# One block of sums, a bf16 spread of the root, an earlier first input and a ranked schedule in a two-layer decoder trunk on eight cores

## The edit

Five things change. The 32 matmuls that sum the squares of a norm are recorded as one operation, not as four. Constants in the root are folded otherwise; it still takes eight VectorE operations. The float32 root is split by bit masks, which differ by partition, into three bf16 parts in the partitions 0, 1 and 2 of each group of 32, with three VectorE operations; the spread is then a bf16 matmul whose selector adds three rows. The transfers of the first two tiles' input are issued ahead of all others on SyncE's queue, those of stream 1 after stream 0's, and the weights from the third piece on wait until stream 0's input has landed. In the schedule, among operations with the same rounded start, TensorE takes those outside the FFN bodies first, the other engines those of the FFN bodies.

```diff
-RS_C = 0.703952253
+RS_C = 0.5 * 0.703952253
...
-CLS = False
+RANK_PE = (0, 1)
+RANK_EV = (1, 0)
...
+FIRST_W = 2
...
-                    key = (round(st * QUANT), o.cls, -pr) if CLS else (round(st * QUANT), -pr)
+                    key = (round(st * QUANT), RANK_PE[o.kind] if e == "pe" else RANK_EV[o.kind], -pr)
...
+        for j in range(3):
+            E.put("dve", lambda e, j=j: e.tensor_reduce(
+                out=ROWS[:, j:j + 1], in_=IDENT[:, :].rearrange("p (g r) -> p g r", r=32)[:, :, j], axis=AX.X,
+                op=ALU.add), ["IDENT"], ["ROWS"])
+        rt = 1.0
+        if SPLIT:
+            E.put("dve", lambda e: e.tensor_reduce(
+                out=KEYS, in_=IDENT[:, :].rearrange("p (g r) -> p g r", r=32)[:, :, 0:3], axis=AX.X, op=ALU.add),
+                ["IDENT"], [("BIG", 0, 0)])
+            E.put("dve", lambda e: e.tensor_scalar(out=SEL[:, :], in0=KEYS, scalar1=rt, scalar2=None, op0=ALU.mult),
+                  [("BIG", 0, 0)], ["SEL"])
+            E.put("dve", lambda e: e.memset(KEEP[:, 0:1], -1), [], ["KEEP"])
+            E.put("dve", lambda e: e.memset(KEEP[:, 1:2], -256), [], ["KEEP"])
+            for j, (hi, lo) in ((0, (-65536, 0)), (1, (-256, -65536))):
+                for c, v in ((0, hi), (1, lo)):
+                    E.put("dve", lambda e, c=c, v=v: e.memset(ROWI[:, 0:1], v), [], [("BIG", 0, 1)])
+                    E.put("dve", lambda e, j=j, c=c: e.copy_predicated(
+                        KEEP[:, c:c + 1], ROWS[:, j:j + 1].bitcast(I32), ROWI[:, 0:1]),
+                        ["ROWS", ("BIG", 0, 1)], ["KEEP"])
...
         def rstd(s, src, name, eps):
 
             b1 = nb(s)
-            for q in range(4):
-                def fn(e, q=q):
-                    ins = None
-                    for kc in (2 * q, 2 * q + 1):
-                        for g in range(4):
-                            ins = nc.tensor.matmul(PS[b1][32 * g:32 * g + 32, 0:128], lhsT=ONES[:, 0:32],
-                                                   rhs=src[:, kc, g * 128:(g + 1) * 128], start=(kc == 0),
-                                                   stop=(kc == 7), tile_position=(0, 32 * g))
-                    return ins
-                rec.add("pe", fn, [(name, s, 2 * q), (name, s, 2 * q + 1), "ONES"], [("PS", b1)], occ=0.12,
-                        lat=0.12 + MM_TAIL)
+
+            def fn(e):
+                ins = None
+                for kc in range(NCH):
+                    for g in range(4):
+                        ins = nc.tensor.matmul(PS[b1][32 * g:32 * g + 32, 0:128], lhsT=ONES[:, 0:32],
+                                               rhs=src[:, kc, g * 128:(g + 1) * 128], start=(kc == 0), stop=(kc == 7),
+                                               tile_position=(0, 32 * g))
+                return ins
+            rec.add("pe", fn, rows(name, s) + ["ONES"], [("PS", b1)], occ=0.65, lat=0.65 + MM_TAIL)
             V, Y, Z = (NR[s][:, i, :] for i in range(3))
             rV, rY, rZ = (("NR", s, i) for i in range(3))
-            sm = 0.24
-            dve(lambda e: e.tensor_scalar(out=V, in0=PS[b1][:, 0:128], scalar1=1.0 / D, scalar2=eps, op0=ALU.mult,
-                                          op1=ALU.add), [("PS", b1)], [rV], sm)
-            dve(lambda e: e.tensor_scalar(out=Y.bitcast(I32), in0=V.bitcast(I32), scalar1=-0.5, scalar2=RS_MAGIC,
-                                          op0=ALU.mult, op1=ALU.add), [rV], [rY], sm)
-            dve(lambda e: e.tensor_tensor(out=Z, in0=Y, in1=Y, op=ALU.mult), [rY], [rZ], sm)
-            dve(lambda e: e.tensor_tensor(out=Z, in0=Z, in1=V, op=ALU.mult), [rZ, rV], [rZ], sm)
-            dve(lambda e: e.scalar_tensor_tensor(out=Y, in0=Z, scalar=-RS_A, in1=Y, op0=ALU.add, op1=ALU.mult),
-                [rZ, rY], [rY], sm)
-            dve(lambda e: e.scalar_tensor_tensor(out=Z, in0=Y, scalar=RS_C * RS_C, in1=Y, op0=ALU.mult, op1=ALU.mult),
-                [rY], [rZ], sm)
-            dve(lambda e: e.tensor_tensor(out=Z, in0=Z, in1=V, op=ALU.mult), [rZ, rV], [rZ], sm)
-            dve(lambda e: e.scalar_tensor_tensor(out=Y, in0=Z, scalar=-3.0, in1=Y, op0=ALU.add, op1=ALU.mult),
-                [rZ, rY], [rY], sm)
+            sm = 0.285
+            if ROOT == "newton":
+                dve(lambda e: e.tensor_scalar(out=V, in0=PS[b1][:, 0:128], scalar1=1.0 / D, scalar2=eps, op0=ALU.mult,
+                                              op1=ALU.add), [("PS", b1)], [rV], sm)
+                dve(lambda e: e.tensor_scalar(out=Y.bitcast(I32), in0=V.bitcast(I32), scalar1=-0.5, scalar2=RS_MAGIC,
+                                              op0=ALU.mult, op1=ALU.add), [rV], [rY], 0.224)
+                dve(lambda e: e.scalar_tensor_tensor(out=Z, in0=Y, scalar=RS_C, in1=Y, op0=ALU.mult, op1=ALU.mult),
+                    [rY], [rZ], sm)
+                dve(lambda e: e.tensor_tensor(out=Z, in0=Z, in1=V, op=ALU.mult), [rZ, rV], [rZ], sm)
+                dve(lambda e: e.scalar_tensor_tensor(out=Y, in0=Z, scalar=-RS_C * RS_A, in1=Y, op0=ALU.add,
+                                                     op1=ALU.mult), [rZ, rY], [rY], sm)
+                dve(lambda e: e.scalar_tensor_tensor(out=Z, in0=Y, scalar=4.0, in1=Y, op0=ALU.mult, op1=ALU.mult),
+                    [rY], [rZ], sm)
+                dve(lambda e: e.tensor_tensor(out=Z, in0=Z, in1=V, op=ALU.mult), [rZ, rV], [rZ], sm)
+                dve(lambda e: e.scalar_tensor_tensor(out=Y, in0=Z, scalar=-3.0, in1=Y, op0=ALU.add, op1=ALU.mult),
+                    [rZ, rY], [rY], sm)
...
+            if SPLIT:
+                Yi, Zi, Vi = Y.bitcast(I32), Z.bitcast(I32), V.bitcast(I32)
+                dve(lambda e: e.tensor_scalar(out=Zi, in0=Yi, scalar1=KEEP[:, 0:1], scalar2=None,
+                                              op0=ALU.bitwise_and), [rY], [rZ], 0.24)
+                dve(lambda e: e.tensor_scalar(out=Vi, in0=Yi, scalar1=KEEP[:, 1:2], scalar2=None,
+                                              op0=ALU.bitwise_and), [rY], [rV], 0.24)
+                YB = Y.bitcast(BF16)[:, 0:128]
+                dve(lambda e: e.tensor_tensor(out=YB, in0=Z, in1=V, op=ALU.subtract), [rZ, rV], [rY], sm)
             b2 = nb(s)
 
             def bc(e):
                 ins = None
                 for g in range(4):
-                    ins = nc.tensor.matmul(PS[b2][:, g * 128:(g + 1) * 128], lhsT=SEL[:, g:g + 1].broadcast_to([128, 128]), rhs=Y, start=True,
-                                           stop=True)
+                    ins = nc.tensor.matmul(PS[b2][:, g * 128:(g + 1) * 128],
+                                           lhsT=SEL[:, g:g + 1].broadcast_to([128, 128]),
+                                           rhs=(YB if SPLIT else Y), start=True, stop=True)
                 return ins
-            rec.add("pe", bc, [rY, "SEL"], [("PS", b2)], occ=0.95, lat=0.95 + MM_TAIL)
+            rec.add("pe", bc, [rY, "SEL"], [("PS", b2)], occ=0.33 if SPLIT else 1.05,
+                    lat=(0.33 if SPLIT else 1.05) + MM_TAIL)
             return b2
...
+            rec.kind = 1
             for j in range(NFF):
                 if early and j == 12:
+                    rec.kind = 0
                     early_stats(s)
+                    rec.kind = 1
...
             if early:
+                rec.kind = 0
                 early_xn(s, NF + (int(stages[0][3]) * 2 + 0) * 8)
+            rec.kind = 1
             for i in range(NCH):
...
+            rec.kind = 0
             norm_out(s, CG, gout, presq, final, 4.0 * EPS if SILU == "tanh" else EPS)
...
+        for s in range(min(NS, ntiles)):
+            rec.cur = s
+            for i in range(NCH):
+                dma("sp", isem[s][i], X[s][:, i, :], xT3[:, i, s * T:(s + 1) * T],
+                    [("X", s - 1, NCH - 1)] if s else [], [("X", s, i)], lat=12.0)
         for k in range(ntiles):
             s = rec.cur = k % NS
-            if k < NS:
-                for i in range(NCH):
-                    dma("sp", isem[s][i], X[s][:, i, :], xT3[:, i, k * T:(k + 1) * T], [], [("X", s, i)])
             sq_ready[s] = False
...
+                if i == FIRST_W:
+                    E.wait("pool", isem[0][NCH - 1], 16)
...
+        for o in order:
+            if o.en == "sp":
+                E.put(o.en, o.fn, o.reads, o.writes, dsem=o.dsem)
         issue()
         for o in order:
+            if o.en == "sp":
+                continue
```

More of the change, by code:

```diff
@@ L31 @@
 QUANT = 16
-CLS = False
+RANK_PE = (0, 1)
+RANK_EV = (1, 0)
 SILU = "tanh"
 HW = True
-LRUT = True
-NARROW = True
+ROOT = "newton"
+SPLIT = True
+ATT2 = False
 STORE_LAG = 4
+FIRST_W = 2
 NF, NM, BIN, CW, CB, BA, BI, LAM, BO, BQ, BK, AO, NPV = 0, 64, 96, 112, 144, 152, 160, 168, 176, 184, 192, 200, 208
@@ L66 @@
     __slots__ = ("i", "s", "en", "fn", "reads", "writes", "occ", "lat", "tab", "piece", "dsem", "preds", "nsucc",
-                 "prio", "cls", "end", "done", "succs")
+                 "prio", "cls", "kind", "end", "done", "succs")
 class Recorder:
@@ L78, in __init__ @@
```

(30 more changed lines are left out.)

## The program it belongs to

```python
# x: (8, 4096, 1024) float32; D_FF = 2816; two layers
def rms_norm(x, g):
    return x * rsqrt(mean(x * x, axis=-1) + 1e-6) * g

def swiglu(x, w_gate, w_up, w_down):
    return (silu(x @ w_gate) * (x @ w_up)) @ w_down

for layer in range(2):
    f = swiglu(rms_norm(h, ...), w_gate[layer, 0], w_up[layer, 0], w_down[layer, 0])
    h = h + 0.5 * rms_norm(f, ...)
    hn = rms_norm(h, ...)
    m = rglru_mixer(hn, ...) if layer == 0 else swa_sink_attention(hn, ...)   # recurrence; window of 128 keys
    h = h + rms_norm(m, ...)
    f = swiglu(rms_norm(h, ...), w_gate[layer, 1], w_up[layer, 1], w_down[layer, 1])
    h = h + 0.5 * rms_norm(f, ...)
```

## Where the time went without the edit

| what | before |
|---|---|
| time, median of 3 runs | 5283.59 us (5279.61 to 5420.65) |
| the profiled execution's own time | 5289.41 us |
| its span on the slowest core | 5288.1 us |
| TensorE matmul busy | 4880.1 us (92%) |
| VectorE busy | 2575.0 us (49%) |
| ScalarE busy | 2116.6 us (40%) |
| GpSimd busy | 212.5 us (4%) |
| TensorE in the chain that ended last | 81% |
| transfer engines, share from 0 to 40 us and from 40 to 132 us | 0.79 and 0.86 |
| transfer engines, share from 132 to 1000 us, and then by the thousand | 0.73, 0.56, 0.44, 0.43, 0.41 |
| TensorE busy from 132 to 1000 us | 750.33 of 868.00 us |

### Its profile

The page is one execution under the profiler, slowest core; times in us unless marked ns, Lnnn a source line. Parts: engine busy times, 40 slices in busy tenths (PEclk is TensorE's granted clock), DMA queues, the critical chain, the costliest instruction groups (busy, mean ns, idle before and its releaser), DMA issues.

```text
span 5288.1 us, 85181 instructions; the slowest of 8 cores (5253.8 to 5288.1 us)
## 1 busy us (share of the span) xinstructions
PE 4880.1 (92%) x26944; PEld 2300.7 (44%) x26944; DVE 2575.0 (49%) x5287; ACT 2116.6 (40%) x4207; POOL 212.5 (4%) x361
## 2 busy tenths in 40 slices
PE   5798799999999989899999989999999998989978
PEld 2343344545444434454544434454544443445443
DVE  2353443655356363656445455355545535355542
ACT  1251522625344261444526244263534426244351
POOL 1000000011000000000000000000000000000000
PEclk9999899999999999999999999999999999999989
DMA  8868786389445433343545443425443534433334
GB/s 188 192 172 202 168 200 170 117 213 216 156 147 155 139 127 136 108 147 132 165 149 161 139 135 118 142 100 171 131 160 135 168 128 136 138 116 125 132 107 116
DMA packets 250584, 787.45 MB, mean 149 GB/s; under 512 B 28592, under 2 KB 28848, under 8 KB 250160
## 3 DMA queue, kind: packets, MB, share of 16 engines
q1 hardware_dynamic: 206496, 654.58, 37.0%
q0 software_dynamic: 43664, 127.42, 13.5%
HBM read 748.34 MB, written 114.82 MB: 163 GB/s over the span
## 4 chain that ended last, share of the span: by engine, by line
PE 81%; DVE 7%; DMA 5%; issue 5%; ACT 1%; SPq 0%; DVEq 0%; POOL 0%; ACTq 0%; POOLq 0%
PE psall L431 77%; DVE X L529 2%; PE psall L493 2%; DMA W<-wdn 2%; DMA W<-wgu 1%; PE psall L466 1%; DVE FB L527 1%; PE psall L861 1%; DMA W<-bdn 1%; ACT FB L439 1%; DVE BIG L761 1%; DMA W<-wmix 1%; DVE BIG L614 0%; DVE SG L611 0%; DMA X<-xT 0%
## 5 line engine op out<-in xcount | busy, mean ns | idle before, releaser
L431 PE MATMUL psall<-XN,W 128*128 128x512 bf16 x12864 | 3019.1, 383 | 151.3 <-DVE HST L732 31.2
L431 PEld LDWEIGHTS psall<-XN,W 128*128 128x128 bf16 x12864 | 1230.9, 99 | 1613.1 <-issue 275.9
L431 PE MATMUL psall<-BIG,W 128*128 128x512 bf16 x5632 | 1309.3, 382 | 54.0 <-DMA W<-wdn 39.1
L439 ACT ACTIVATE SG<-psall 128x512 f32<-128x512 f32 x704 | 419.3, 598 | 1561.7 <-PE psall L431 1312.5
L614 DVE TENSOR_TENSOR BIG<-SG,psall 128x512 bf16<-128x512 f32 x704 | 477.1, 683 | 827.6 <-PE psall L431 823.6
L431 PEld LDWEIGHTS psall<-BIG,W 128*128 128x128 bf16 x5632 | 546.8, 98 | 715.5 <-issue 96.4
L611 DVE SCALAR_TENSOR_TENSOR SG<-SG,psall 128x512 f32<-128x512 f32 x704 | 478.4, 684 | 667.8 <-ACT SG L439 352.0
L439 ACT ACTIVATE FB<-psall 128x512 f32<-128x512 f32 (+1 forms) x384 | 282.9, 742 | 497.9 <-PE psall L431 487.4
L439 ACT ACTIVATE SQ<-X 128x512 bf16<-128x512 f32 x336 | 207.9, 630 | 213.1 <-DVE X L529 162.4
L512 DVE SCALAR_TENSOR_TENSOR XN<-X,PV,psall 128x512 bf16<-128x512 f32 x336 | 228.7, 741 | 125.2 <-PE psall L493 124.9
L814 DVE TENSOR_REDUCE ST<-psall 128x1 f32<-128x512 f32 x256 | 169.4, 686 | 242.9 <-PE psall L431 241.8
(11 more groups left out here) (96 smaller groups left out, 3025.2 us busy)
## 6 DMA issues: line engine op xcount, KB each, us to landing
W<-bgu SPq DMA_DIRECT2D x616, 512.0 KB, 4.6
W<-bdn SPq DMA_DIRECT2D x448, 352.0 KB, 4.2
W<-bmix SPq DMA_DIRECT2D x147, 512.0 KB, 4.9
W<-wgu POOLq DMA_DIRECT2D x88, 512.0 KB, 11.6
bgu<-W SPq DMA_DIRECT2D x88, 512.0 KB, 11.0
W<-wdn POOLq DMA_DIRECT2D x64, 352.0 KB, 10.9
bdn<-W SPq DMA_DIRECT2D x64, 352.0 KB, 8.1
outT<-X POOLq DMA_DIRECT2D x64, 256.0 KB, 5.3
```

The lines of the kernel that those rows point to most:

```text
L431: ins = nc.tensor.matmul(out_ap, lhsT=la, rhs=ra, start=(start and i == 0), stop=(stop and i == n - 1))
L439: rec.add("act", lambda e: e.activation(out=out, in_=in_, func=func, **kw), reads, writes, occ=t - 0.095, lat=t, tab=tab)
```

## On the chip

New time over old: 0.9632, so faster.

The changed kernel takes 5089.14 us (median of four runs; the three compared took 5084.14 to 5089.69). Against the kernel before the ratio is 0.9632, 95% interval 0.9604 to 0.966, which on 5283.59 us is 194 us.

A forecast was written before the change was run, and what follows sets the result against it. TensorE, busy 92% of the span, was taken to set the time. Gains of 85 + 20 + 25 less 35 us made 95 us, so 5189 us was predicted, between 5115 and 5250.

The forecast's parts named there:

- The ranking: In the schedule's tie-breaking among operations with the same rounded start: counted as zero, between 30 us lost and 30 us won.
- The way to slower: Evictions ranked over norms on VectorE and ScalarE: 96 norms held back 2 us each, 190 us lost, 5379 us; chance 0.04.
- The spread in bf16: Norm roots spread over partitions on TensorE: bf16 instead of float32 matmuls cut 116.5 us to about 30, gaining 85.
- The sums in one block: Norms' sums of squares on TensorE: one block placed once all squares are there may save 20 of some 50 us waits.
- The early input: At the start: stream 0's input there near 25 us instead of 56; counted 25 us, as delayed weights then set the pace.
- The split's VectorE time: Three added VectorE operations per norm, some 1.1 us on each chain; TensorE waits only now and then: 15 us lost.
- Waits for weights in the first pass: In the first pass over the weights, transfers give part of the saving back as waits: 20 us lost.

## Looking back

### Why the prediction was right in direction and wrong in size

The prediction summed gains of 85 us (bf16 spread), 20 (sums in one block) and 25 (early input), took off 15 (the split's VectorE operations) and 20 (waits for weights), and counted the ranking as zero: 5189 us, against the measured 5089. The main cause of the gain is the rank in the schedule, by which FFN evictions (the operations that take finished results out of the PSUM banks) go first on VectorE and ScalarE and the work outside the FFN first on TensorE. Put alone into the kernel before, it took the time to 5151 to 5157 us, ratio 0.9731: 142 of the 194 us (120 to 164 by the interval). Taken alone out of the changed kernel, it left 5341 to 5358 us, slower than the kernel before. The other parts add the rest, 52 us by the two ratios (0.9731 less 0.9632, on 5283.59 us).

- **The ranking, counted as zero, between 30 us lost and 30 won: wrong, and the step that failed.** It is worth 142 us, and the prediction gave no reason for the zero. With the ranks alone TensorE's waits fell from 408 to 331 us and its busy time from 4880.1 to 4824.2 us. The fall of 77 us in the waits is spread over many rows: 22 us under FFN evictions on VectorE, 32 under the recurrence's state (31.7 us to nothing), 21 under ScalarE's reads of PSUM (28.7 to 7.7), 15 under the root (50.6 to 36.1), while waits for weights grew by 9. Why the wait for the recurrence's state went is not shown; with the sums in one block alone, without ranks, it went too. Of the 56 us of busy time most is the clock, by an estimate: 324 us at the lower level before and 236 us after, and half of the 88 us between them is 44.
- **The way to slower, norms held back by evictions ranked over them by 2 us each, with nothing of the other stream to fill it: the filling was wrong.** A norm's last sixteen operations did take longer with the ranks alone, 15.2 us in the one looked at against 10.1 us unbroken, but TensorE worked on the other stream all that time; its wait for the root ahead of the spread grew only from 27.7 to 34.8 us. What hurts is the reverse: in the changed kernel without ranks, sixteen norm operations of one stream filled VectorE for 10.1 us while the other's matmuls waited 6.38 us for their banks.
- **The spread in bf16, 85 us: right as engine time, mis-sized as time.** TensorE's busy time in it fell by 78 us. But with the float32 spread put back the kernel took 5125 to 5127 us, only some 37 us more: TensorE then waited 45 us less.
- **The sums in one block, 20 us of waits: right in sign here, for another reason.** With four pieces put back the kernel took 5137 us, 48 us more, and the wait for squares hardly moved (85.8 against 80.1 us), so most of it does not come from the pieces. The block saves busy time, 50 us in the sums, which the prediction did not count: each piece interrupts the large matmuls. The Trainium skill, TensorEngine Tiling (Array Packing), Key Properties, says that a change of the tiling mode drains the engine; the trace is in line with it, with 110.7 us for the sums in pieces of eight and 60.4 us in one block, but no run tells a drain from another price of an interruption. Alone on the kernel before, however, the block cost 88 us, so its worth hangs on the rank.
- **The early input, 25 us: right.** The first weight matmul starts 38 us earlier, and with the input late again the kernel took 5114.79 us, 26 us more, in a single run.
- **The split's VectorE time, 15 us: not shown.** The wait of the spread went from 27.8 to 39.7 us, but it is 39.8 us too with the float32 spread put back and the split left out, so its growth is not the split's.
- **Waits for weights in the first pass, 20 us given back: right, but not all.** TensorE's waits for the float32 weights, which only the first pass loads, went from 73.1 to 96.2 us, 23 us more (for the gate and up weights alone from 21.3 to 53.1 us). Its waits for the bf16 weights of the later passes grew by another 30 us, 13.6 to 43.9, which the prediction did not count.

So the sum of 95 us left out the largest part. That the parts it named come near in sum is partly luck, since the spread was put too high (85 against some 37 us) and the block too low (20 against 48 us). The measured 5089 us lies below the range's 5115 us. The undone parts do not add up (about 260 + 37 + 48 + 26 us against 194); the likely reason, which was not tried, is that each changes the order in which the others are scheduled. Which of the two ranks does more, TensorE's or the evictions', was not tried, and neither were the refolded constants and the new duration estimates of the norm's operations alone.

### What to carry to other kernels

Where two streams share engines in a fixed order, the rule that breaks ties deserves a term of its own in the sum; here a gain came from letting work that frees PSUM banks go ahead of work that merely continues a long chain, together with the opposite rank on TensorE. One order can be behind small waits under many names: the ranks alone took 77 us of waits here, of which only 22 stood under FFN evictions on VectorE, so add the waits up before calling the rule neutral. And a part's saved engine time need not be its worth (the spread: 78 us saved, some 37 us won), which can even turn to a loss under another order (the block: 48 us won with the ranks in the changed kernel, 88 us lost alone on the kernel before).

### What the runs showed that was not expected

- The same 32 small matmuls cost TensorE about 1.23 us per norm in four pieces and 0.67 us in one block (110.7 and 60.4 us over the 90 norms that read SQ, 2880 matmuls of 32 each), with the same mean duration of a matmul (233 and 229 ns).
- Waits went with a lower clock: without ranks TensorE waited 156 us longer than in the changed kernel (538.0 against 381.9) and was also busy 95 us longer for the same matmuls (4801.5 against 4706.7), with 275 us more at 1.2 GHz (518 against 243). After one wait of 6.38 us the granted clock was 0.50 for four microseconds, where it had been 1.00.
